# Context columns of the queries' and the gate's projection moved into the steps of a recurrent walk

## The edit

For the queries' tiles r2 to r5 and the gate's tiles g0 to g4 the tile phase now projects only the 512 latent columns (`latents_pe`). Their 256 context columns are projected in products of 128 columns, two groups of 8 for a tile, inside the steps of a walk: r(p+1) in steps 0 to 5 and g(p) in steps 2 to 8 of walk p, one product between the step's solving and its state products and the rest at its end. They go to the unused upper halves of PSUM banks 5 and 7. The weights of g(p) are read in walk p and again in the tile phase of pair p + 2, from the same ring slot; the slot of r(p+1) and v(p+1) is given back in the walk instead of after tile v. VectorE mixes the latent queries where it mixed all of them, and the context queries later, after the other operands; the products with the queries follow for both directions.

```diff
--- before.py
+++ after.py
@@ -2284,8 +2284,57 @@
             mm = pe.matmul(k.ps[:, bank + b, 0:tn], wv[:, kk, (i % 2) * P:(i % 2 + 1) * P], k.H[:, kk, t0:t0 + tn],
                            start=(kk == 0), stop=(kk == DT - 1))
     mm.then_inc(*k.says(PE, "tile", tile))
+    if i % 2 and tile not in LATE_SLABS:
+        k.mark(PE, "slab used", g)
+
+
+LATE_SLABS = [f"v{q}" for q in range(2, RT)]
+
+
+def latents_pe(k, tile, bank):
+
+    pe, i = k.nc.tensor, TILES.index(tile)
+    g = k.slab("ev_in", i // 2)
+    wv = k.slab_view("ev_in", i // 2, DT, 2 * P)
+    pe.wait_ge(*k.when("slab", g))
+    for kk in range(DT):
+        mm = pe.matmul(k.ps[:, bank, :], wv[:, kk, (i % 2) * P:(i % 2 + 1) * P], k.H[:, kk, TC:TA], start=(kk == 0), stop=(kk == DT - 1))
+    mm.then_inc(*k.says(PE, "tile", tile))
     if i % 2:
         k.mark(PE, "slab used", g)
+
+
+CONTEXT_AT = {"r": 5, "g": 7}
+
+
+def context_ps(k, tile):
+    return k.ps[:, CONTEXT_AT[tile[0]], T - TC:T]
+
+
+def context_step_pe(k, tile, n):
+
+    pe, i, (a, kk) = k.nc.tensor, TILES.index(tile), divmod(n, DT)
+    wv = k.slab_view("ev_in", i // 2, DT, 2 * P)
+    at = slice(a * P, (a + 1) * P)
+    if n == 0:
+        pe.wait_ge(*k.when("slab", k.slab("ev_in", i // 2)))
+    mm = pe.matmul(context_ps(k, tile)[:, at], wv[:, kk, (i % 2) * P:(i % 2 + 1) * P], k.H[:, kk, at], start=(kk == 0), stop=(kk == DT - 1))
+    if n == 2 * DT - 1:
+        mm.then_inc(*k.says(PE, "context tile", tile))
+        if tile[0] == "r":
+            k.mark(PE, "slab used", k.slab("ev_in", i // 2))
+
+
+def walk_fill(p):
+
+    r = [(f"r{p + 1}", n) for n in range(2 * DT)] if 1 < p + 1 < RT else []
+    g = [(f"g{p}", n) for n in range(2 * DT)] if p + 1 < RT else []
+    at = {c: [] for c in range(NK)}
+    for c, n in enumerate((3, 3, 3, 3, 2, 2)):
+        at[c], r = at[c] + r[:n], r[n:]
+    for c, n in zip(range(2, 9), (1, 1, 2, 2, 3, 3, 4) if p else (2, 2, 2, 2, 2, 3, 3)):
+        at[c], g = at[c] + g[:n], g[n:]
+    return at
 
 
 def wide_mm(k, bank, lhsT, rhs, *event):
@@ -2527,9 +2576,15 @@
     pe.wait_ge(*k.when("decay sigmoid", q, 0))
     tile_pe(k, f"k{q}", 2)
     pe.wait_ge(*k.when("rate", q, 1))
-    tile_pe(k, "GF0" if q == 1 else f"g{q - 2}", 0)
+    if q == 1:
+        tile_pe(k, "GF0", 0)
+    else:
+        latents_pe(k, f"g{q - 2}", 1)
     pe.wait_ge(*k.when("decay sigmoid", q, 1))
-    tile_pe(k, f"r{q}", 4)
+    if q == 1:
+        tile_pe(k, "r1", 4)
+    else:
+        latents_pe(k, f"r{q}", 4)
     if q == 1:
         pe.wait_ge(*k.when("four gate", 0))
         tile_pe(k, "GF1", 0)
@@ -2544,7 +2599,7 @@
 
     pe = k.nc.tensor
     pe.wait_ge(*k.when("head centred", RT - 2))
-    tile_pe(k, f"g{RT - 2}", 0)
+    latents_pe(k, f"g{RT - 2}", 1)
     head_variance_pe(k, RT - 2)
     pe.wait_ge(*k.when("masked", RT - 1, 1, 2))
     tile_pe(k, f"g{RT - 1}", 2)
@@ -2583,9 +2638,36 @@
     v.tensor_scalar(k.KK[:], k.SRC[1], rw(k, q, 4), None, ALU.mult).then_inc(*k.says(DVE, "keys scaled", q))
 
 
+def mix_latents_dve(k, ol, pl, s, *event):
+
+    v = k.nc.vector
+
+    def more(o, i, j):
+        return v.scalar_tensor_tensor(o, i, s[:, j:j + 1], o, ALU.mult, ALU.add)
+    settled(k, v.tensor_scalar(ol, pl, s[:, 0:1], None, ALU.mult))
+    settled(k, more(by_row(ol)[:, :, 1:], by_row(pl)[:, :, :-1], 1))
+    settled(k, more(by_row(ol)[:, :, :-1], by_row(pl)[:, :, 1:], 2))
+    settled(k, more(ol[:, GRID_W:], pl[:, :-GRID_W], 3))
+    more(ol[:, :-GRID_W], pl[:, GRID_W:], 4).then_inc(*k.says(DVE, "mixed", *event))
+
+
+def mix_context_dve(k, oc, pc, s, *event):
+
+    v = k.nc.vector
+
+    def more(o, i, j):
+        return v.scalar_tensor_tensor(o, i, s[:, j:j + 1], o, ALU.mult, ALU.add)
+    settled(k, v.tensor_scalar(oc, pc, s[:, 0:1], None, ALU.mult))
+    settled(k, more(oc[:, 1:TC], pc[:, 0:TC - 1], 5))
+    settled(k, more(oc[:, 0:TC - 1], pc[:, 1:TC], 6), "context mixed", *event)
+
+
 def mix_queries_dve(k, q):
 
     k.nc.vector.wait_ge(*k.when("tile", f"r{q}"))
+    if q > 1:
+        mix_latents_dve(k, k.SRC[0][:, TC:TA], k.ps[:, 4, :], k.MUX[:, q, :], "r", q)
+        return
     mix_dve(k, k.SRC[0], k.ps[:, 4, 0:TC], k.ps[:, 5, :], k.MUX[:, q, :], "r", q)
 
 
@@ -2665,6 +2747,11 @@
         v.tensor_tensor(F, F, LW, ALU.mult).then_inc(*k.says(DVE))
         v.wait_ge(*k.now(DVE))
         v.tensor_tensor(A, A, LW, ALU.mult).then_inc(*k.says(DVE))
+    if q > 1:
+        v.wait_ge(*k.when("context tile", f"r{q}"))
+        mix_context_dve(k, r[:, 0:TC], context_ps(k, f"r{q}"), k.MUX[:, q, :], "r", q)
+    for d in range(2):
+        AR = k.AR[q % 2][:, d, :, :, :]
         for to, at in TOKENS[d]:
             cs = slice(to.start // CK, to.stop // CK)
             v.tensor_tensor(AR[:, cs, 1, :], AR[:, cs, 1, :], by_chunk(r[:, at]), ALU.mult).then_inc(*k.says(DVE))
@@ -2975,7 +3062,7 @@
 
 def walk_pe(k, p):
 
-    pe = k.nc.tensor
+    pe, fill = k.nc.tensor, walk_fill(p)
     pe.wait_ge(*k.when("corner kept", p, 1))
     pe.wait_ge(*k.when("values back", p))
     pe.wait_ge(*k.when("by token", p, 5))
@@ -3005,6 +3092,8 @@
             mm.then_inc(*k.says(PE, "solved", p, d, c))
             if c + 1 < NK:
                 state_values_pe(k, p, d, c)
+        for step in fill[c][:1]:
+            context_step_pe(k, *step)
         if 0 < c < NK - 1:
             for d in range(2):
                 state_kept_pe(k, p, d, c)
@@ -3028,7 +3117,11 @@
         if c + 1 < NK:
             rhs_values_pe(k, p, 1, c + 1)
         if c:
+            if c == 8 and 1 < p + 1 < RT:
+                pe.wait_ge(*k.when("context mixed", "r", p + 1))
             out_values_pe(k, p, 0, c)
+        for step in fill[c][1:]:
+            context_step_pe(k, *step)
     out_values_pe(k, p, 1, NK - 1)
     for d in range(2):
         pe.wait_ge(*k.when("solved kept", p, d, NK - 1))
@@ -3085,12 +3178,15 @@
 def head_gate_act(k, p):
 
     a, bank, to = k.nc.scalar, 2 if p == RT - 1 else 0, gate_home(k, p)
+    context = k.ps[:, bank, 0:TC] if p == RT - 1 else context_ps(k, f"g{p}")
     a.wait_ge(*k.when("tile", f"g{p}"))
+    if p < RT - 1:
+        a.wait_ge(*k.when("context tile", f"g{p}"))
     if p < RT - 1:
         a.wait_ge(*(k.when("head done", p - 1) if p else k.when("fourier gated", 0)))
     else:
         a.wait_ge(*k.when("end of operands", p))
-    a.activation(to[:, 0:TC], k.ps[:, bank, 0:TC], ACT.Silu).then_inc(*k.says(ACTE))
+    a.activation(to[:, 0:TC], context, ACT.Silu).then_inc(*k.says(ACTE))
     a.activation(to[:, TC:TA], k.ps[:, bank + 1, :], ACT.Silu).then_inc(*k.says(ACTE, "head gate", p))
     log_exp_act(k)
```

## What the kernel has to compute

```python
def even_mixer(hc, hl, rows, w_in, mu, ..., w_out, need_ctx):
    def proj(h, shift_fn):
        u = h @ w_in
        s, gate_r, four, gate_f = jnp.split(u, [N_SHIFT, N_SHIFT + RWKV_W, N_SHIFT + RWKV_W + FOUR_W], axis=-1)
        s = (s + (shift_fn(s) - s) * mu).astype(jnp.float32)
        r, k0, v, wl_f, wl_b, al_f, al_b = jnp.split(s, cuts, axis=-1)
        return r, k0, v, (wl_f, wl_b), (al_f, al_b), gate_r, four, gate_f

    pc = proj(hc, bishift)                       # context, 256 tokens
    pl = proj(hl, lambda t: qshift(t, rows))     # latents, 512 tokens
    for d in range(2):
        ...
        s_ctx, yc = rwkv7_scan(*tc[:6], zeros, d == 1)
        _, yl = rwkv7_scan(*tl[:6], s_ctx, d == 1)
        ...
    def finish(o, gate_r, four, gate_f):
        ...
        yr = o.astype(gate_r.dtype) * jax.nn.silu(gate_r)
        ...

def rwkv7_scan(r, w, k, v, kk, bb, s0, reverse):
    def step(s, inp):
        r_t, w_t, k_t, v_t, kk_t, b_t = inp
        sa = jnp.einsum('bhij,bhj->bhi', s, kk_t)
        s = s * w_t[:, :, None, :] - sa[..., None] * b_t[:, :, None, :] + v_t[..., None] * k_t[:, :, None, :]
        return s, jnp.einsum('bhij,bhj->bhi', s, r_t)
    ...
```

## Where the time went without the edit

| what | value |
|---|---|
| time, median of 3 runs | 2465.68 us (2462.25 to 2467.44) |
| profiled execution | 2466.06 us, span 2464.7 us |
| mean granted TensorE clock | 0.975 |
| TensorE (PE) busy | 2318.0 us, 94% |
| VectorE (DVE) busy | 1670.8 us, 68% |
| ScalarE (ACT) busy | 638.7 us, 26% |
| TensorE's longest wait in the mixer, last combining products for the inverse | 8.8 us |
| chain that ended last | PE 85%, DVE 10%, ACT 2%, issue 2%, DMA 1% |

### Its profile

One profiled execution on the slowest core, in us unless ns is written; L12 is line 12 of the kernel. 1 busy time (PEld: TensorE's weight loads), 2 busy tenths in 40 slices (PEclk: granted clock), 3 DMA queues, 4 the chain that ended last, 5 costly groups with the idle time before them and its releaser, 6 DMA issues.

```text
span 2464.7 us, 39583 instructions
## 1 busy us (share of the span) xinstructions
PE 2318.0 (94%) x17034; PEld 1686.0 (68%) x17034; DVE 1670.8 (68%) x2816; ACT 638.7 (26%) x1314; POOL 235.3 (10%) x261
## 2 busy tenths in 40 slices
PE   7999989999997999999999999989997998999997
PEld 3676558888883788888756666676675653556973
DVE  3785377887798889878848879779787114262443
ACT  1314331111003311111143344444443313101111
POOL 2000000211541002034400000000000000000000
PEclk9999999999998999999999999999998999999999
DMA  8232325545432233343321101001010112111102
GB/s 333 88 117 77 137 94 172 178 169 170 170 124 70 93 129 128 131 155 133 108 103 39 54 5 36 21 20 37 3 36 19 76 58 87 53 51 69 35 18 102
DMA packets 42222, 227.90 MB, mean 92 GB/s; under 512 B 4736, under 2 KB 4864, under 8 KB 25792
## 3 DMA queue, kind: packets, MB, share of 16 engines
q1 hardware_dynamic: 21456, 140.56, 15.8%
q0 software_dynamic: 20016, 82.72, 9.8%
q10 hardware_dynamic: 576, 2.11, 0.2%
HBM read 219.07 MB, written 6.29 MB: 91 GB/s over the span
## 4 chain that ended last, share of the span: by engine, by line
PE 85%; DVE 10%; ACT 2%; issue 2%; DMA 1%; POOL 0%; SPq 0%; DVEq 0%; ACTq 0%; POOLq 0%
PE ps L682 20%; PE ps L2284 10%; PE ps L306 7%; PE ps L904 7%; PE ps L3368 3%; PE ps L2065 3%; PE ps L1038 3%; PE ps L1716 2%; PE ps L454 2%; PE ps L3557 2%; PE ps L2294 2%; PE ps L2303 2%; PE ps L1237 1%; PE ps L3004 1%; PE ps L1077 1%
## 5 line engine op out<-in xcount | busy, mean ns | idle before, releaser
L2284 PE MATMUL ps<-H,ring 128*128 128x256 f32 (+1 forms) x832 | 271.4, 487 | 5.4 <-ACT LW L2503 2.6
L682 PE MATMUL ps<-right_sums,left_sums 128*128 128x256 f32 x1056 | 242.8, 379 | 2.7 <-DVE left_sums L662 2.7
L2284 PEld LDWEIGHTS ps<-H,ring 128*128 128x128 f32 x832 | 157.4, 190 | 112.9 <-issue 92.8
L682 PEld LDWEIGHTS ps<-right_sums,left_sums 128*128 128x128 f32 x1056 | 200.5, 190 | 30.6 <-DVE left_sums L662 3.5
L306 PE MATMUL ps<-H,ring 128*128 128x512 f32 (+1 forms) x480 | 179.5, 536 | 2.1 <-DVE Kr L3320 1.2
L682 PE MATMUL ps<-H,ring 128*128 128x256 f32 x704 | 163.7, 384 | 12.8 <-ACT H L625 12.8
L904 PE MATMUL ps<-G,ring 128*128 128x256 f32 x704 | 159.8, 379 | 0.0
L682 PEld LDWEIGHTS ps<-H,ring 128*128 128x128 f32 x704 | 134.1, 192 | 35.5 <-issue 12.8
L306 PEld LDWEIGHTS ps<-H,ring 128*128 128x128 f32 x480 | 91.0, 190 | 89.8 <-issue 86.4
L904 PEld LDWEIGHTS ps<-G,ring 128*128 128x128 f32 x704 | 134.0, 190 | 18.3
L376 POOL DMA_DIRECT2D ada_late<-ada_rest x104 | 55.9, 538 | 685.2 <-DVE mod L356 377.4
(11 more groups left out here) (590 smaller groups left out, 4690.4 us busy)
## 6 DMA issues: line engine op xcount, KB each, us to landing
ada_late<-ada_rest POOLq DMA_DIRECT2D x104, 512.0 KB, 3.7
ring<-w_up SPq DMA_DIRECT2D x44, 1024.0 KB, 4.8
ring<-w_down SPq DMA_DIRECT2D x16, 1024.0 KB, 4.8
ring<-od_in SPq DMA_DIRECT2D x16, 1024.0 KB, 4.9
ring<-ev_in SPq DMA_DIRECT2D x15, 1024.0 KB, 4.8
ada_early<-ada_rest POOLq DMA_DIRECT2D x24, 512.0 KB, 4.7
ada_first_sb<-ada_first SPq DMA_DIRECT2D x8, 1024.0 KB, 16.3
ring<-ab_in SPq DMA_DIRECT2D x7, 1024.0 KB, 6.5
```

The lines of the kernel that those rows point to most:

```text
L682: return pe.matmul(product(k, n, j), lhsT[:, i, :], rhs[:, i, :], start=(i == 0), stop=(i == 3))
L2284: mm = pe.matmul(k.ps[:, bank + b, 0:tn], wv[:, kk, (i % 2) * P:(i % 2 + 1) * P], k.H[:, kk, t0:t0 + tn], start=(kk == 0), stop=(kk == DT ...
```

## Measured

The edit cost 2.0% of the run time.

| | before | after |
|---|---|---|
| time, median | 2466.56 us (4 runs) | 2514.21 us (4 runs, 2511.23 to 2517.69) |
| ratio | 1 | 1.0197, 95% interval 1.0177 to 1.0218 |
| profiled span | 2464.7 us | 2516.4 us |
| mean granted TensorE clock | 0.975 | 0.961 |
| TensorE busy | 2318.0 us | 2355.4 us |

The kernel became 2.0% slower, about four times what was forecast and outside the range.

A forecast was written before the change was run, and what follows sets the result against it. It took TensorE and VectorE as tightly matched in tile phases, TensorE and ScalarE as releasing each other in walks. Walks +12 to 22, changing +3, margin -10.2: about +10 us; clock +2: 2478 us, range 2460 to 2495.

The forecast's parts named there:

- The margin: Tile phases: inverse back 2.56 us before TensorE needs it; four phases lose 7.3 us each, gain about 10.2 us in sum.
- The removed and the added products' own time: Tile phases lose 3.65 us a tile, nine tiles; walks get the same columns as 288 records, again 32.8 us.
- The idle time in a step: Walk steps: 0.25 to 0.5 us of idle TensorE in each of 43 filled steps hides 11 to 21 us.
- The price of changing: Walks: changing between quarter-array and full-array products adds a few us, 3 in the sum.
- The clock: Ahead of four walks: up to 4.7 us of new waiting for the inverse lowers TensorE's granted clock, 2 us added in all.
- VectorE's later mixing of the context: End of a walk: VectorE has some 9.5 us of slack, so the later mixing stays hidden.
- The way to the other side: Walks: denser steps lift the clock from 0.88 towards 1 and hide nearly all products, 2456 us; faster had chance 0.17.

The follow-up runs named there:

- emptied walks: Changed kernel with 14 of 16 context products of each moved tile left out: 2477.5 us; with five unread products in TensorE's wait as well: 2462.4 us.

## Afterwards

### Why the prediction was wrong

The forecast was 2478 us, range 2460 to 2495, slower at 0.70. The direction was right; the measured 2514.2 us is 48 us above the kernel before and not 12. The main cause has two halves. About 24 to 26 us are the clock: the shortened tile phase makes TensorE stand still for 4.25 us ahead of the combining products (those that need VectorE's inverse) of four pairs, and the granted clock is at half for them and for the start of the walk behind them. With that wait filled by five products that nobody reads, the kernel took 2488.2 us. The other half are the moved products themselves: read from its steps at full clock, they lengthened the walks (twelve steps a pair, in which TensorE and ScalarE release each other) by 39 us, more than they cost in a dense row, and taking them out of the tile phases gave back only 10 us, with 3 more in VectorE's stretch. With seven eighths of them left out as well, the kernel took 2462.4 us.

- **The margin: right.** The prediction read that the inverse is back 2.56 us ahead of TensorE's combining products and that shorter tiles can win no more than that. The stretch from the inverse to the first combining product shrank from 2.56 to 0.06 us in each of four pairs, 10 us in sum, although 7.3 us of products had gone in each. Behind it VectorE sets the phase, and its own stretch got only 0.7 us shorter.
- **The removed and the added products' own time: right.** 32.7 us of records left the tile phases; in a dense row the same columns cost the same, 0.228 us for a record of 256 and 0.114 for one of 128.
- **The idle time in a step: right. The price of changing: wrong.** The prediction counted 0.25 to 0.5 us of idle TensorE in each of 43 steps, 11 to 21 us hidden, and set only 3 us against it for changing between quarter-array and full-array products. In the trace a step has 0.25 us of idle time at its end and 0.15 ahead of the identity products, 43 x 0.40 = 17 us, and the products did take it up. But a pair of changes, into the full array and back, costs about 0.28 us (0.09 ahead of the first full-array record, 0.10 between the first and the second, 0.09 behind the last), and each step had two such pairs: an estimate of 43 x 0.56 = 24 us where 3 had been allowed. So in sum nothing was hidden: 33 + 24 - 17 = 40 us by this estimate, 39 by the steps. At full clock a step of 2.17 us took 2.78, 3.00 and 3.22 us with two, three and four products: 0.23 us for each further one at the step's end, its full price in a dense row, and 0.36 for the one in the middle. With all at the end the steps took 2.65, 2.87 and 3.10 us. The Trainium skill, "TensorEngine Tiling (Array Packing)", Key Properties, says that changing the tiling mode, and not just the tile, drains TensorE; the trace is in line with that, with its 0.28 us for two changes, though no run separates a drain from another cause. The walks' growth at full clock is 8.6 us for 32 products (the steps' growths added: four of 0.83 and five of 1.05), 4 x 8.6 + 4.4 = 39 us for all, where 15 to 25 had been forecast.
- **The clock: the sign right, the size wrong.** The prediction had seen a granted clock of 0.66 in the last walk, behind a wait of 8.8 us, against 0.88 in another, and allowed 2 us for four new waits. The waits of 4.25 us were enough: the combining products of pairs 1 to 4 took 12.1 us at a clock of 0.50 instead of 7.8, and the first steps of the walk also ran at half. By the trace 4.3 us in the combining products and about 10.2 - 8.6 = 1.6 in the walk, four times, are 24 us; filling the wait took away 26, a little more, as the filled variant had less half clock than even the kernel before (13.7 us against 23.9 in these pairs; 88.0 with the wait open). The kernel before held what this term needed: the last pair's combining products follow a wait and took 12.1 us at 0.50, the other pairs' do not and took 7.7 to 7.8. The Trainium skill, "TensorE: Matmul & The Clock Gate", Part 1, says that TensorE's clock is halved when it has been idle and that pauses between bursts of products bring the half clock back each time; that is what these four periods show, 0.50 behind each wait.
- **VectorE's later mixing of the context: right.** It stays inside VectorE's idle time; in the kernel after VectorE still waits 9.0 us for the end of pair 1's walk, with 9.4 before.
- **The way to the other side: did not come.** The prediction gave 2456 us if fuller steps lifted the walks' clock and hid the products. In two walks with the wait filled the clock was full throughout; they still took 32.6 us against 26.

Put together from the runs: 26 (wait filled) + 26 (seven eighths of the products left out as well) - 4 (that last variant against the kernel before) = 48 us, a sum that closes by itself. With the products' clock-free price of about 39 us from the steps, 24 us of clock and 13 us given back (10 from the margin, 3 from VectorE's stretch) the trace gives 50, where 51.7 was the difference of the two spans; the rest lies ahead of these periods and behind them and was not followed up.

Open: why two of four walks behind a fully filled wait had no half clock, when the walks of the kernel before all had some; why a standstill of 0.8 to 0.9 us comes with the early fall in some pairs and not in others; and what the standstills of up to 1.5 us in the emptied walks are.

### What to carry to other kernels

Before work is taken off an engine, read how long the other side leaves it waiting then: here 2.56 us could be won and 7.3 were removed, so most of the removal turned into a standstill. A standstill of a few microseconds ahead of light products was not free here; price it with stretches of the same trace that follow a wait (12.1 us against 7.7 here), and weigh leaving work there rather than moving it all (only work that nobody reads was tried in that place). A short gap between dependent quarter-array products is no room for a full-array product: set the price of changing and changing back (0.28 us here) against the idle time of the gap (0.25 and 0.15 us here) before any of it is counted as hidden.

### What was not expected of the hardware

- The clock fell late: in pair 3 a stretch of 2.7 us inside the wait was still granted 1.00, and the 12.1 us of combining products behind it, in which TensorE shows 11.1 us busy, all ran at 0.50. It is the work after the wait that paid.
- A fall also comes without a wait. In pair 1 of the kernel before there was none, and yet it came at the end of the combining products, after 6.9 us of them at full clock (the clock is the third number from the end):

```profile
1512.04:1518.95 6.91, 5.93 (x193) 5.78 (x192) 6.69 (x12) 2.97 (x6) 0.00 (x0) 1.00 0.43 154
1519.00:1525.80 6.80, 6.29 (x134) 5.36 (x136) 6.66 (x12) 3.20 (x15) 0.00 (x0) 0.50 0.01 4
1525.85:1545.90 20.05, 19.18 (x670) 16.27 (x664) 11.43 (x18) 11.00 (x56) 0.00 (x0) 1.00 0.02 4
```

- A filling of unread products was cheaper than a pause: five of them, 4.4 us of TensorE in each of four pairs, made the changed kernel 26 us faster.
